# A hybrid attention and convolution layer on eight cores: parked half by blocks, rotations in pieces, denominators inverted by ScalarE, next rows behind the output

## What was changed

- **Parked half by blocks.** `CH` is laid out by blocks of 128 columns of each plane, for `acc` and `catC` alike. The parked half is loaded in four transfers of a quarter (`unpark`), each once its block has been merged: at steps 15, 19 and 23 of the last pair and after it. An output row waits only for its block's quarter.
- **Denominators.** The gathers, VectorE's reciprocal, the store and the broadcast are gone. `inverse` on ScalarE computes exp(-ln(den)) of the 64 equal rows of each head, two steps after the merge (its steps 15, 19, 23, and 3 of the next pair), two Ln of 64x512 and one Exp of 128x512. GpSimd's `normalise` waits for it, and stands 3 steps after the merge in its list in place of 8.
- **Rotations** in four pieces, one a step from `ends + 4`, where the whole stood at `ends + 5`; the projections of the next pair are spread over 15 steps, not 16.
- **Values.** V4 and V1 have a signal each; V4 is loaded at step 0, V1 at step 2 (both at step 3 before), V16 of the next pair at step 10 (12 before).
- **Next rows** stand `LAG = 4` output rows later. `gpost` and the first three residual rows are loaded by ScalarE's queue at steps 11, 13 and 16 of the last pair.
- **Bands** are built by VectorE, one ahead of each full unit of the first stage.

```diff
...
-upto = min(total, -(-(n + 1) * total // 16))
+upto = min(total, -(-(n + 1) * total // 15))
...
-catC = CH[:, :].bitcast(BF16).rearrange("p (k r n) -> p k r n", k=4, r=4)
+catC = CH[:, :].bitcast(BF16).rearrange("p (b k r n) -> p b k r n", b=4, k=4, r=4)
...
-acc = [CH[:, 2048 * h:2048 * (h + 1)].rearrange("p (r n) -> p r n", r=4) for h in range(2)]
+acc = CH[:, :].rearrange("p (b h r n) -> p b h r n", b=4, h=2, r=4)
...
-gpb = area(4608, 1024)
-xt2s = [area(5632 + 1024 * i, 1024) for i in range(4)]
...
+gpb = area(0, 1024)
+xt2s = [area(6144 + 1024 * i, 1024) for i in range(4)]
...
-                at = N - ends[bt] - 7
+                at = N - ends[bt] - 8
...
-            for b in range(4):
-                at = N - merge_step(b)
-                if at >= 5 and (at - 5) % NSTEP == 0 and (at - 5) // NSTEP < 4:
-                    inverse_out(job, (at - 5) // NSTEP, b)
-                if at >= 7 and (at - 7) % NSTEP == 0 and (at - 7) // NSTEP < 4:
-                    inverse_in(job, (at - 7) // NSTEP, b)
-                if at >= 1 and (at - 1) % NSTEP == 0 and (at - 1) // NSTEP < 4:
-                    den_gather(job, (at - 1) // NSTEP, b)
         e.wait_ge(sem["pe_pv"], m.at("pe_pv", (job, 3, NSTEP - 1, 1)))
-        e.dma_start(out=gpb, in_=gpostd[:, :]).then_inc(sem["ld_gpost"], 16)
-        m.put("ld_gpost", job, 16)
-        for t in range(4):
-            load_residual(job, t)
+        load_residual(job, 3)
...
-        for t in range(-4, max(NTE, len(steps))):
-            if 0 <= t + 4 < len(steps):
-                a_step(job + 1, t + 4)
-            if 4 <= t + 4 < NTE:
-                load_residual(job, t + 4)
+        for n in range(min(4, len(steps))):
+            a_step(job + 1, n)
+        for t in range(1, max(NTE, len(steps) + LAG)):
+            if t + 3 < NTE:
+                load_residual(job, t + 3)
+            if 4 <= t - LAG + 4 < len(steps):
+                a_step(job + 1, t - LAG + 4)
...
-        e.wait_ge(sem["rn_in"], m.at("rn_in", (job, gb)))
+        e.wait_ge(sem["act_inv"], m.at("act_inv", (job, gb)))
...
-        for g in range(4):
-            if g >= 1:
-                e.wait_ge(sem["pe_c1"], m.at("pe_c1", ("ab", job, 5 * g - 1)))
-                load_w(job, g + 1)
-            for s in range(4 * g, 4 * g + 4):
-                e.tensor_tensor(out=band[s].rearrange("p k (r c) -> p (k r) c", r=4), in0=ident32.unsqueeze(1).to_broadcast([128, 36, 32]),
-                                in1=taps[:, s, :].unsqueeze(2).to_broadcast([128, 36, 32]), op=ALU.mult).then_inc(sem["pool_band"], 1)
-                m.put("pool_band", (job, s))
+        for g in range(1, 4):
+            e.wait_ge(sem["pe_c1"], m.at("pe_c1", ("ab", job, 5 * g - 1)))
+            load_w(job, g + 1)
...
-                at = N - merge_step(b) - 8
+                at = N - merge_step(b) - 3
...
-            e.wait_ge(sem["ld_park"], m.at("ld_park", job))
...
         if t % 4 == 0:
+            e.wait_ge(sem["ld_k%d" % (t // 4)], m.at("ld_k%d" % (t // 4), job))
             e.wait_ge(sem["pool_cat"], m.at("pool_cat", ("cat", job, 12 + t // 4)))
...
-                cat = catA[:, kc] if kc < 4 else catC[:, kc - 4]
-                ins = e.matmul(PB[b4 + nh], lhsT=cat[:, t % 4, 128 * (t // 4):128 * (t // 4) + 128], rhs=wblk[nh][:, kc, :],
+                b = t // 4
+                cat = catA[:, kc, t % 4, 128 * b:128 * b + 128] if kc < 4 else catC[:, b, kc - 4, t % 4, :]
+                ins = e.matmul(PB[b4 + nh], lhsT=cat, rhs=wblk[nh][:, kc, :],
...
-            e.wait_ge(sem["pool_band"], m.at("pool_band", (job, s + 3)))
+            e.wait_ge(sem["dve_band"], m.at("dve_band", (job, s + 3)))
...
         if s == 8:
-            e.wait_ge(sem["ld_v41"], m.at("ld_v41", (job, hp)))
+            e.wait_ge(sem["ld_v4"], m.at("ld_v4", (job, hp)))
+        if s == 10:
+            e.wait_ge(sem["ld_v1"], m.at("ld_v1", (job, hp)))
...
-        for t in range(max(NTE + 1, len(steps))):
+        for t in range(max(NTE + 1, len(steps) + LAG)):
             if t < NTE:
                 out_rows(job, t)
-            if t < len(steps):
-                a_step(job + 1, t)
+            if 0 <= t - LAG < len(steps):
+                a_step(job + 1, t - LAG)
...
+    def load_mid(job, hp):
+        if hp > 0:
+            e.wait_ge(sem["pe_pv"], m.at("pe_pv", (job, hp - 1, NSTEP - 3, 1)))
+        e.dma_start(out=V4m, in_=value_sources(hp)[1]).then_inc(sem["ld_v4"], 16)
+        m.put("ld_v4", (job, hp), 16)
+
     def load_near(job, hp):
-        _, mid, near = value_sources(hp)
         if hp > 0:
             e.wait_ge(sem["pe_pv"], m.at("pe_pv", (job, hp - 1, NSTEP - 1, 1)))
-        e.dma_start(out=V4m, in_=mid).then_inc(sem["ld_v41"], 16)
-        e.dma_start(out=V1, in_=near).then_inc(sem["ld_v41"], 16)
-        m.put("ld_v41", (job, hp), 32)
+        e.dma_start(out=V1, in_=value_sources(hp)[2]).then_inc(sem["ld_v1"], 16)
+        m.put("ld_v1", (job, hp), 16)
+
+    def inverse(job, hp, b):
+
+        gb = 4 * hp + b
+        f = fin[gb % 3]
+        r = R[gb % 2]
+        e.wait_ge(sem["dve_acc"], m.at("dve_acc", (job, hp, 4 + b, 1)))
+        if gb >= 2:
+            e.wait_ge(sem["pool_cat"], m.at("pool_cat", ("cat", job, gb - 2)))
+        e.activation(out=r[0:64, :], in_=f[0][64:128, :], func=AF.Ln)
+        e.activation(out=r[64:128, :], in_=f[1][0:64, :], func=AF.Ln).then_inc(sem["act_inv"], 1)
+        m.put("act_inv", ("ln", job, gb))
+        e.wait_ge(sem["act_inv"], m.at("act_inv", ("ln", job, gb)))
+        e.activation(out=r, in_=r, func=AF.Exp, scale=-1.0).then_inc(sem["act_inv"], 1)
+        m.put("act_inv", (job, gb))
+
+    def unpark(job, b):
+
+        e.wait_ge(sem["dve_acc"], m.at("dve_acc", (job, 3, 4 + b, 1)))
+        if b == 0:
+            e.wait_ge(sem["st_park"], m.at("st_park", job))
+        e.dma_start(out=catF[:, 2048 * b:2048 * b + 2048], in_=parkd[:, 2048 * b:2048 * b + 2048]).then_inc(sem["ld_k%d" % b], 16)
+        m.put("ld_k%d" % b, job, 16)
+
+    def first_residuals(job, t):
+        if t == 0:
+            e.wait_ge(sem["pe_score"], m.at("pe_score", (job, 3 * NSTEP - 1)))
+            e.dma_start(out=gpb, in_=gpostd[:, :]).then_inc(sem["ld_gpost"], 16)
+            m.put("ld_gpost", job, 16)
+            e.wait_ge(sem["pe_pv"], m.at("pe_pv", (job, 3, 7, 1)))
+        e.dma_start(out=xt2s[t], in_=x_rows(job, t, Q0)).then_inc(sem["ld_f%d" % t], 16)
+        m.put("ld_f%d" % t, (job, t), 16)
...
         for N in range(4 * NSTEP):
+            for b in range(4):
+                at = N - merge_step(b) - 2
+                if at >= 0 and at % NSTEP == 0:
+                    inverse(job, at // NSTEP, b)
...
-            if hp < 3 and n == 12:
+            if hp < 3 and n == 10:
                 load_far(job, hp + 1)
-            if hp > 0 and n == 3:
+            if hp > 0 and n == 0:
+                load_mid(job, hp)
+            if hp > 0 and n == 2:
                 load_near(job, hp)
-        e.wait_ge(sem["dve_acc"], m.at("dve_acc", (job, 3, 7, 1)))
-        e.wait_ge(sem["st_park"], m.at("st_park", job))
-        e.dma_start(out=catF, in_=parkd[:, :]).then_inc(sem["ld_park"], 16)
-        m.put("ld_park", job, 16)
+            if hp == 3 and n in (11, 13, 16):
+                first_residuals(job, (11, 13, 16).index(n))
+            if hp == 3 and n in (15, 19, 23):
+                unpark(job, (n - 15) // 4)
+        unpark(job, 3)
+        inverse(job, 3, 3)
...
-                ins = e.tensor_copy(out=acc[h][:, g, :].rearrange("p (n a) -> p n a", a=4), in_=src.rearrange("p (a n) -> p n a", a=4))
+                ins = e.tensor_copy(out=acc[:, :, h, g, :].rearrange("p b (n a) -> p b n a", a=4),
+                                    in_=src.rearrange("p (a b n) -> p b n a", a=4, b=4))
...
+            if i < 4:
+                s = 4 * g + i
+                e.tensor_tensor(out=band[s].rearrange("p k (r c) -> p (k r) c", r=4), in0=ident32.unsqueeze(1).to_broadcast([128, 36, 32]),
+                                in1=taps[:, s, :].unsqueeze(2).to_broadcast([128, 36, 32]), op=ALU.mult).then_inc(sem["dve_band"], 1)
+                m.put("dve_band", (job, s))
...
-                ins = e.tensor_tensor(out=catC[:, g, i, :], in0=PB[bs + 2], in1=sigts2[un % 2], op=ALU.mult)
+                ins = e.tensor_tensor(out=catC[:, :, g, i, :], in0=PB[bs + 2].rearrange("p (b n) -> p b n", b=4),
+                                      in1=sigts2[un % 2].rearrange("p (b n) -> p b n", b=4), op=ALU.mult)
...
-                at = N - ends[bt] - 5
-                if at >= 0 and at % NSTEP == 0 and at // NSTEP < 3:
-                    rotate(job, at // NSTEP + 1, bt)
-            for b in range(4):
-                at = N - merge_step(b) - 4
-                if at >= 0 and at % NSTEP == 0 and at // NSTEP < 4:
-                    gb = 4 * (at // NSTEP) + b
-                    e.wait_ge(sem["den_in%d" % (b % 2)], m.at("den_in%d" % (b % 2), (job, gb // 4, b)))
```

(10 more changed lines are left out.)

102 lines of the change are left out of this document (42 added, 60 removed).

## The program it belongs to

```python
h = rms_norm(x, norm_pre);  z = h @ w_in                  # 1024 -> 3584
q, k, v, g_attn, c_a, c_b, g_conv = split(z)              # 7 x 512
q, k = rope_partial(q), rope_partial(k)                   # first 16 of 64 channels a head
parts = [window(q, k, v, w, d) for (w, d) in ((128, 1), (512, 4), (2048, 16))]
attn = sum(num * exp(m - m_all)) / sum(den * exp(m - m_all)) * silu(g_attn)
u = depthwise_conv31(c_a * sigmoid(c_b)) + conv_b
conv = (silu(layer_norm(u)) @ w_pw + b_pw) * silu(g_conv)
y = x + rms_norm(concat(attn, conv) @ w_out, norm_post)
```

## Baseline

| | us |
|---|---|
| median of 3 runs | 2106.4 (2104.3 to 2190.4) |
| the profiled execution | 2100.7, span 2099.2 |
| granted TensorE clock, mean of the span | 0.875 of 2.4 GHz |
| attention of jobs 0, 1, 2 | 366 to 585, 1044 to 1261, 1759 to 1987 |
| output with next rows, jobs 0 and 1 | 585 to 762, 1261 to 1443 |
| output of job 2 | 1987 to 2099 |
| first stage of job 0, 79 to 185: busy | PE 91, VectorE 37, ScalarE 36, GpSimd 36 of 106 |
| lone next rows before job 2, scalings from 1421.06 to 1439.37 | 8 of them, 2.6 apart |
| a row tile (512 KB) from issue to landing, median | 5.8 |
| DMA issues on ScalarE's queue, each | 0.34 to 0.55 |

### Its profile

The page is one execution under the profiler, slowest core; times in us unless marked ns, Lnnn a source line. Parts: engine busy times, 40 slices in busy tenths (PEclk is TensorE's granted clock), DMA queues, the critical chain, the costliest instruction groups (busy, mean ns, idle before and its releaser), DMA issues.

```text
span 2099.2 us, 31307 instructions; the slowest of 8 cores (2075.2 to 2099.2 us)
## 1 busy us (share of the span) xinstructions
PE 1486.8 (71%) x10704; PEld 740.8 (35%) x10704; DVE 1009.8 (48%) x1464; ACT 859.0 (41%) x1342; POOL 478.2 (23%) x395
## 2 busy tenths in 40 slices
PE   1677898887534657789888761566678998876556
PEld 1333333444412323333344440233233343443322
DVE  5541520675616844262167570785524403666626
ACT  3522533554404543253355541445415334554422
POOL 0131220133320023131013332002310300233321
PEclk9998999998757979999999976797799999998678
DMA  7433326243335842333524425576322234434256
GB/s 181 125 51 79 75 69 146 66 114 97 83 125 181 262 120 51 78 76 83 132 66 120 113 66 170 164 251 159 66 57 61 69 98 99 102 94 106 59 182 202
DMA packets 189563, 235.98 MB, mean 112 GB/s; under 512 B 102496, under 2 KB 153312, under 8 KB 187872
## 3 DMA queue, kind: packets, MB, share of 16 engines
q1 hardware_dynamic: 110688, 127.01, 20.9%
q0 software_dynamic: 40848, 59.98, 14.5%
q10 hardware_dynamic: 37872, 46.99, 7.8%
HBM read 202.17 MB, written 50.53 MB: 120 GB/s over the span
## 4 chain that ended last, share of the span: by engine, by line
PE 42%; DMA 22%; DVE 14%; issue 8%; ACT 5%; POOLq 3%; SPq 3%; POOL 2%; DVEq 0%; ACTq 0%
PE psall L652 23%; DMA s_AR<-rnorm 11%; PE psall L682 5%; PE psall L719 3%; PE psall L780 3%; DMA rnorm<-s_small 3%; POOLq L505 3%; DVE s_AR L1240 3%; DVE s_AR L1059 2%; DMA s_small<-s_AR 2%; PE psall L704 2%; DVE s_AR L1205 2%; PE psall L762 2%; POOL s_AR L595 2%; DMA s_AR<-s_AR 2%
## 5 line engine op out<-in xcount | busy, mean ns | idle before, releaser
L652 PE MATMUL psall<-s_hT,s_wblk 128*128 128x512 bf16 (+1 forms) x2752 | 612.3, 375 | 37.7 <-ACT s_AR L932 20.9
L1021 ACT ACTIVATE s_AR<-psall 128x1024 bf16<-128x1024 f32 x288 | 290.2, 1024 | 228.6 <-PE psall L762 223.0
L652 PEld LDWEIGHTS psall<-s_hT,s_wblk 128*128 128x128 bf16 x2752 | 253.0, 100 | 330.2 <-issue 79.0
L780 PE MATMUL psall<-s_AR 128*128 128x128 bf16 x2304 | 207.8, 238 | 143.5 <-DVE s_AR L1205 126.7
L1205 DVE TENSOR_TENSOR s_AR<-s_AR,s_cb 128x1024 bf16<-128x1024 bf16 x288 | 246.7, 875 | 94.6 <-ACT s_AR L1021 94.4
L641 PE MATMUL psall<-s_cb,s_AR 128*128 128x128 bf16 x640 | 65.7, 265 | 263.2 <-DVE s_AR L1059 244.8
L780 PEld LDWEIGHTS psall<-s_AR 128*128 128x128 bf16 x2304 | 149.8, 106 | 196.0 <-issue 182.7
L762 PE MATMUL psall<-s_AR 64*128 64x128 bf16 x2304 | 144.1, 252 | 24.0 <-DMA s_AR<-s_AR 23.5
L670 PE MATMUL psall<-s_wblk,s_catA 128*128 128x512 bf16 x384 | 109.7, 412 | 69.6 <-DMA s_CH<-park 50.8
L719 PE MATMUL psall<-s_wblk,s_hT 128*128 128x512 bf16 x640 | 153.7, 390 | 0.0
L641 PEld LDWEIGHTS psall<-s_cb,s_AR 128*128 128x128 bf16 x640 | 50.9, 119 | 287.8 <-issue 285.9
(11 more groups left out here) (87 smaller groups left out, 1622.0 us busy)
## 6 DMA issues: line engine op xcount, KB each, us to landing
s_AR<-xw SPq DMA_DIRECT2D x128, 512.0 KB, 5.8
y<-s_AR POOLq DMA_DIRECT2D x48, 512.0 KB, 5.5
vscr<-s_AR SPq DMA_DIRECT2D x96, 192.0 KB, 2.1
s_AR<-vscr ACTq DMA_DIRECT2D x12, 1536.0 KB, 7.5
s_AR<-rnorm SPq DMA_DIRECT2D x48, 256.0 KB
s_AR<-vscr ACTq DMA_DIRECT2D x12, 960.0 KB, 8.4
s_AR<-vscr ACTq DMA_DIRECT2D x12, 816.0 KB, 12.5
s_wblk<-wcv POOLq DMA_DIRECT2D x12, 768.0 KB, 9.8
```

The lines of the kernel that those rows point to most:

```text
L652: ins = e.matmul(ps, lhsT=wblk[slot][:, kc, c0:c0 + 128], rhs=cols(kc), start=(kc == 0), stop=(kc == 7))
L780: ins = e.matmul(value_out(s, p, acc_bank(hp, g, h)), lhsT=value_rows(s, p)[:, 64 * h:64 * h + 128], rhs=P[N % 3][:, 512 * h + 128 * p:512 ...
L1021: e.activation(out=P[N % 3], in_=PSALL[:, b0:b0 + 1024], func=AF.Exp, scale=0.125).then_inc(sem["act_exp"], 1)
```

## Timing with the edit

New time over old: 0.932, so faster.

The changed kernel takes 0.932 of the time of the one before (95% interval 0.930 to 0.935): its executions lie at 1962 to 1963 us, those of before at 2104 to 2106. The profiled execution took 1962.05 us, against 2100.7: 139 us less, where 161 were forecast (1940 by that measure, 1945 by the median).

What follows compares the result with a forecast made beforehand. TensorE was busy 71%, waiting some 600 us, no other engine near full; the denominators' round trip held 16% of the chain. Gains 34 + 100 + 27 = 161 took 2100.7 to 1940, 1945 as median; range 1905 to 1985.

Steps and rivals of the forecast that it cites:

- Bands: First stage: building bands on VectorE ends four held scaling rows of 7.95 us, 4 x 6.67 = 27 us gained.
- Between the jobs: Stretches behind the attentions: earlier output rows and transposes give 41, 32 and 27 us, 100 in all, bounds 40 and 125.
- the last part: Behind the last attention, with no next job: first output goes at +15.5 in place of +42.4 us, 27 gained.
- GpSimd's ending: Stage end between jobs 0 and 1: TensorE's 7.85 us wait for GpSimd is covered by eight lone rows, 7 gained.
- lone rows: Between jobs: next-job rows computed without an output row beside them, 2.2 us each in job 0, 2.6 in job 1.
- Attention: The three attention parts get shorter by 13, 11 and 10 us, 34 in all; bounds 150 gained and 15 lost.
- Rotation: Attention, each pair: in four pieces, a 1.6 us gather wait and some 2 of pieces show, 3.6 us for 5.75.
- Inverses: Attention: ScalarE's 1.8 us a block, charged 1.3 us in steps 15, 19, 23 and 1 at step 3.
- Masks held beside GpSimd: Attention: VectorE's masks stay held beside GpSimd's normalising, already contained in the 1.98 us step, so no extra charge.
- the first: Rival on ScalarE: two table reloads for each of 48 inverses cost 144 us, ending at 2089; chance 0.07.
- The lock: Rival in attention: ScalarE's inverses wait for GpSimd's products and hold the exponentials, ending above 2148 us; chance 0.03.
- The attention at its bare steps: Rival in attention: inverses and rotation pieces hide, 60 us more gained, ending at 1885 us; chance 0.12.

Runs made afterwards that it cites:

- e7: The changed kernel with GpSimd issuing the next job's first two weight blocks ahead of the last output row's store; 1957 to 1960 us, ratio 0.934 to before.
- e6: The changed kernel with both rotations two steps later, from 6 steps behind a half's last projection instead of 4; 1943 to 1945 us, ratio 0.926 to before.
- e5: The kernel before with only the denominators' inverse moved to ScalarE and GpSimd multiplying 3 steps behind a merge instead of 8; ratio 0.963 to before.
- e4: The changed kernel with only the first two inverses of a job formed, so its output is not the reference's; ratio 0.933 to before.
- e13: The changed kernel with rotations two steps later and only the first two inverses of a job formed, output not the reference's; ratio 0.931 to before.

## Afterwards

### Why the prediction was right, and where its terms missed

**Direction and range.** Faster, at 1962, inside the forecast's own range of 1905 to 1985; 17 us above the 1945. The stages before and behind the attentions came as worked out. In the attentions under half of the forecast came by the medians of the cores, and all of that in pair 3.

**Bands: right.** 27 forecast; 26 by stages in the result and 29 in the run that undid it, with the 7.95 us row gone and back.

**Between the jobs: right in mechanism, 100 against 92.** The transposes came at 32.9 for 31.5, the first output row at 16.6 for 15.5, the last part gave 26.7 for 27. The term that was mis-sized is "GpSimd's ending, begun with the last row of output, is covered by eight lone rows: 7": the last store went out at 683.78, the weights only at 689.88 behind its landing, and TensorE still waited 4.60 us for GpSimd's queue, 3.25 less than the 7.85 of the earlier trace rows and not 7; e7 took that wait away and gave 2 us in that stretch. And job 0's lone rows, priced at 2.2 each, took 2.75 (eight scalings from 683.40 to 702.64), 4 us in all. Between jobs 1 and 2 twelve lone rows took 2.8 us each, for 2.6 forecast.

**Attention: 34 forecast, 24 on the slowest core, 15 by the medians of the cores.** Part of it is the base: core 2 of before, from which the terms were taken, had attentions 0.5 to 7 us longer than the median core. Pair 3 was right: 15 less forecast, 16 measured. Pairs 0 to 2 were to give 19 and took 3 more. What the runs show of their terms:

- *Rotation, 3.6 us for 5.75 of each pair.* The wait in it, 1.6, was near the 1.9 measured, in part by luck: the gather took 8.0 us and not 7.3, and the scatter ahead of it in SyncE's queue, which the term does not have, puts its issue off by about a microsecond. But before it was no more than 2.0, so the nine waits fell by 1 us in sum. e6 shows that 19 us lay there, and e5 that rotation in pieces, value loads and the plan of 15 steps together brought nothing over the kernel before with the inverse. What the pieces alone cost or gave was not tried.
- *Inverses, 1.3 us each in steps 15, 19 and 23.* The three instructions cost ScalarE 1.9, as worked out, and the steps that hold them did take 1.4 to 2.0 more. But "ScalarE is the bound" there was wrong for the stretch: in e4, with the inverses gone, ScalarE waited in most bare steps, which took 1.5 to 2.2 us, held by masks, TensorE's waits and its lower clock, and the sum gained 7 us where 1.3 and 1 would give some 48. The 0.95 us spacing in the earlier trace rows holds for the three steps behind a projection; there TensorE, at full clock, gives the scores 0.9 us apart as well, and it does not last.
- *Masks held beside GpSimd, which "the 1.98 us has in it".* It had the holds of before. The mean mask went from 0.875 to 0.943 us, 21 us over 288 of them; which part of the change did that was not separated.
- *The granted clock, for which there is no term.* The steps are priced as before, and TensorE stood at 1.2 GHz for 203 us of the attentions instead of 152. In e6 it is 164. In e5 it is 155, and yet the attentions there sum to within 1 us of the changed kernel's, which speaks against a large share of it, unless the pieces gave back what it took. It was not separated from the waits that it goes with.

**Rivals.** No table load appeared between the exponentials and the logarithms, so the first is refuted, as the Trainium skill (ScalarE: Activation LUTs, Table sets: the hidden batching unit) would have it. The lock: the logarithm did wait for GpSimd, 11.1 us in all, as its group says, and not the 203 that the rival needed.

```profile
L921 ACT ACTIVATE s_AR<-s_AR 64x512 f32<-64x512 f32 x48 | 30.2, 629 | 25.9 <-DVE s_AR L1119 14.1 <-POOL s_catA L509 11.1
```
The attention at its bare steps did not come: most bare steps took more than 0.95 us.

### What to carry to other kernels

A spacing that an engine keeps for a few steps, behind a projection or while it catches up behind a stall, is not the pace of the stage, and the engine that works without a gap there is not its bound: take the work away in a run before you price what you add to it. Take the landing time of a small transfer from rows with the same large transfers in flight; its place in the queue told nothing here. Before one long wait is taken for all of its kind, take the mean over cores and pairs. Read the granted clock beside every stretch whose steps are priced. Undoing the parts one by one told that one of six carried more than half of the gain, and that two (rotations in pieces and value loads), seen only together, carried none.

### What the runs showed of the hardware beyond expectation

- A VectorE instruction with two SBUF inputs that meets a GpSimd one ends about half a microsecond behind it, down to 64x512 products: a mask of 0.69 us took 1.54 to 1.75 and ended 0.54 or 0.55 behind in four rows of e4 and e13, and a rotation piece of 0.55 took 1.61. Beside four band builds without a gap, 2.1 us each, a 1.28 us scaling was held through all four (7.95), not through one.
- Removing work from ScalarE made the attention longer (208.1 for 200.5 us in job 0), with the masks held longer in the mean (1.081 for 0.970 us).
- ScalarE's copy of 128x544 bf16 to every fourth element took 1.41 us, its eviction of 128x512 from PSUM 0.60.
- Four gathers of 48 KB land 4.2 us after the first issue with no weight transfer in flight and 8.0 beside one (medians), whether or not four scatters stand just ahead of them on the queue.
- Eight matmuls of 128x128 on 128 rows took 0.62 us at a granted clock of 1.00 and 1.01 at 0.50; a bare step of attention took 0.9 us at the first and, in e4 with TensorE busy nearly throughout, 1.5 at the second.
